# Prompt attention with the queries on the output partitions of the value products

**Profile.** One profiled execution on the slowest core, in us unless ns is written; L12 is line 12 of the kernel. 1 busy time (PEld: TensorE's weight loads), 2 busy tenths in 40 slices (PEclk: granted clock), 3 DMA queues, 4 the chain that ended last, 5 costly groups with the idle time before them and its releaser, 6 DMA issues.

```text
span 2918.9 us, 51689 instructions
## 1 busy us (share of the span) xinstructions
PE 2754.1 (94%) x20531; PEld 2534.9 (87%) x20531; DVE 1662.4 (57%) x2687; ACT 991.2 (34%) x1715; POOL 206.4 (7%) x298
## 2 busy tenths in 40 slices
PE   7999999999999799999999999999978866999999
PEld 7999998787887699999977999999955545999999
DVE  7848753545453687585522433345568843685783
ACT  5525432121212354253213221223235522452451
POOL 0000012212121000000001000000010023000000
PEclk9999999999999899999989999999979988999999
DMA  3222232424242322222335222232140045222222
GB/s 123 84 99 93 88 116 73 167 73 166 73 166 73 123 95 86 92 92 86 118 112 190 65 84 81 80 95 80 59 159 1 2 145 178 97 86 97 79 87 91
DMA packets 83176, 288.32 MB, mean 99 GB/s; under 512 B 10465, under 2 KB 18721, under 8 KB 82353
## 3 DMA queue, kind: packets, MB, share of 16 engines
q1 hardware_dynamic: 64224, 212.37, 22.6%
q0 software_dynamic: 18768, 73.42, 7.2%
HBM read 260.97 MB, written 33.16 MB: 101 GB/s over the span
## 4 chain that ended last, share of the span: by engine, by line
PE 84%; DVE 7%; issue 3%; DMA 2%; ACT 2%; POOL 1%; POOLq 1%; ACTq 0%; DVEq 0%
PE ps L576 47%; PE ps L697 7%; PE ps L699 7%; PE ps L701 7%; PE ps L1182 4%; DVE att_stats L2269 1%; PE ps L1803 1%; PE ps L1779 1%; DVE probs L2281 1%; PE ps L2171 1%; PE ps L1233 1%; DMA sample_state<-in_state 1%; DVE probs_T L2291 1%; DMA out_state_s<-sample_state 1%; DVE w_low L448 1%
## 5 line engine op out<-in xcount | busy, mean ns | idle before, releaser
L448 DVE TENSOR_TENSOR w_low<-w_staged,w_high 128x1024 fp32r<-128x1024 f32 (+1 forms) x220 | 303.8, 1381 | 410.2 <-ACT w_high L443 400.1
L443 ACT ACTIVATE w_high<-w_staged 128x1024 fp32r<-128x1024 f32 (+1 forms) x220 | 252.7, 1149 | 825.0 <-PE ps L576 687.3
L697 PE MATMUL ps<-xh_s,w_high 128*128 128x288 f32 x912 | 270.1, 296 | 1.9 <-issue 1.9
L699 PE MATMUL ps<-xl_s,w_high 128*128 128x288 f32 x912 | 269.3, 295 | 0.0
L701 PE MATMUL ps<-xh_s,w_low 128*128 128x288 f32 x912 | 268.5, 294 | 0.0
L576 PE MATMUL ps<-hh_s,w_high 128*128 128x288 f32 x1056 | 223.8, 293 | 4.2 <-DVE w_low L448 4.2
L576 PE MATMUL ps<-hl_s,w_high 128*128 128x288 f32 x1056 | 226.6, 295 | 0.0
L576 PE MATMUL ps<-hh_s,w_low 128*128 128x288 f32 x1056 | 224.7, 293 | 0.0
L697 PE MATMUL ps<-t_high,w_high 128*128 128x288 f32 x684 | 201.6, 295 | 0.5 <-DVE w_low L861 0.5
L699 PE MATMUL ps<-t_low,w_high 128*128 128x288 f32 x684 | 201.9, 295 | 0.0
L701 PE MATMUL ps<-t_high,w_low 128*128 128x288 f32 x684 | 201.4, 295 | 0.0
(11 more groups left out here) (442 smaller groups left out, 6373.8 us busy)
## 6 DMA issues: line engine op xcount, KB each, us to landing
w_staged<-in_wa SPq DMA_DIRECT2D x210, 512.0 KB, 3.6
w_staged<-in_wb SPq DMA_DIRECT2D x64, 704.0 KB, 4.0
w_next_pair<-in_wa SPq DMA_DIRECT2D x60, 512.0 KB, 3.7
sample_state<-in_state POOLq DMA_DIRECT2D x32, 512.0 KB, 7.2
out_state_s<-sample_state POOLq DMA_DIRECT2D x32, 512.0 KB, 4.6
cmp_pages<-in_pages_cmp POOLq DMA_DIRECT2D x36, 256.0 KB, 4.8
cmp_pages<-in_pages_cmp SPq DMA_DIRECT2D x28, 256.0 KB, 4.9
k_pages<-in_pages_k SPq DMA_DIRECT2D x32, 128.0 KB, 3.4
```

What stands on the lines that cost most here:

```text
L443: act.activation(wh[:, slot, 0:size], wf[:, slot, 0:size], ACT.Copy).then_inc(hi_ready, 1)
L448: dve.tensor_tensor(wl[:, slot, 0:size], wf[:, slot, 0:size], wh[:, slot, 0:size].bitcast(F32), ALU.subtract).then_inc(lo_ready, 1)
L697: pe.matmul(ps[:, product_bank(p, j), 0:HALF], w_hi[:, cols], x_hi[:, k, :], start=(p in (1, 7, 2) and k == 0), stop=False, skip_group_che ...
L699: pe.matmul(ps[:, product_bank(p, j), 0:HALF], w_hi[:, cols], x_lo[:, k, :], start=False, stop=False, skip_group_check=True)
```

**Timings so far.**

| | us |
|---|---|
| time, median of 3 runs | 2913.97 (2913.48 to 2914.88) |
| profiled execution, own time | 2920.56 |
| span of its profile | 2918.9 |
| TensorE (PE) busy | 2754.1, 94% |
| VectorE (DVE) busy | 1662.4, 57% |
| ScalarE (ACT) busy | 991.2, 34% |
| attention loop, first transposes to last value products | 2168.0 to 2349.9 |

**Computes.**

```python
s_c = einsum('bqghd,bcgd->bqghc', qg, k_c) * scale          # compressed, 31 blocks
p_c = softmax(where(valid_c, s_c, NEG)) * valid_c
o_c = einsum('bqghc,bcgd->bqghd', p_c, v_c)
...
p_s = softmax(where(valid_k, s_s, NEG))                      # selected
o_s = einsum('bqghn,bgqnd->bqghd', p_s, v_s)
...
p_w = softmax(where(valid_w, s_w, NEG))                      # window
o_w = einsum('bqghk,bkgd->bqghd', p_w, v_w)
o = g[..., 0:1] * o_c + g[..., 1:2] * o_s + g[..., 2:3] * o_w
return o.reshape(b, nq, NSA_HEADS * HEAD_DIM)                # 16 heads of 64
```

**Modification.** The probabilities are transposed unscaled, straight behind the exponential. In the value products the operands change places: a transposed probability tile (128 x 128) is stationary and v_tok (64 columns) streams, so that queries lie on the output partitions. Each branch has columns of its own in bank 6 (`branch`), and VectorE brings the branches together in SBUF (`added`): it copies the compressed branch, whose gate is in its probabilities already, then adds each other branch times its gate over its sum, which is now a scalar of each partition. One transpose for each query tile (`turned_out`, 32 in all) puts the sum back with head columns on the partitions, in bank 7, where it is split as before. The split comes three steps later. A few semaphores of the gates are merged. The diff, with its accumulator declaration and semaphore names cut:

```diff
@@ q_pe / q_dve
-            mm.then_inc(gsel_done, 1)
+            mm.then_inc(gate_turned, 1)
...
-            dve.wait_ge(gsel_done, 1)
+            dve.wait_ge(gate_turned, 2)
...
@@ att_pe
+        def branch(slot, g):
+            return ps[:, 6, slot * P + g * DH:slot * P + (g + 1) * DH]
...
             def turned(n):
-                pe.wait_ge(a_p, n + 1)
+                pe.wait_ge(a_exp, n + 1)
...
+            def compressed(t, i):
+                rows = slice(32 * i, 32 * i + 32)
+                for g in range(2):
+                    pe.matmul(branch(2, g), pct[g][rows, t, :], vcr[rows, group(t, g):group(t, g) + DH],
+                              start=True, stop=True, skip_group_check=True)
+
             def values(n):
                 t, i, j = part(n)
+                past(pe, a_d, n)
+                if j == 0:
+                    compressed(t, i)
                 pe.wait_ge(a_ptv, n + 1)
                 pe.wait_ge(a_pta, n + 1)
-                if i == j == 0:
-                    past(pe, a_o, t - 1)
-                def to(g):
-                    return ps[half(g), 6 + t % 2, i * P:(i + 1) * P]
...
-                        pe.matmul(to(g), vcr[rows, group(g):group(g) + DH], pct[g][rows, t, :], start=True,
-                                  stop=False, skip_group_check=True)
-                for k in range(i + 1):
-                    for g in range(2):
-                        c0 = 256 * j + group(g)
-                        mm = pe.matmul(to(g), v_tok[:, k, c0:c0 + DH], prt[:, n % 2, g, k * P:(k + 1) * P],
-                                       start=False, stop=(j == 1 and k == i), skip_group_check=True)
+                for g in range(2):
+                    c0 = 256 * j + group(t, g)
+                    for k in range(i + 1):
+                        mm = pe.matmul(branch(j, g), prt[:, n % 2, g, k * P:(k + 1) * P], v_tok[:, k, c0:c0 + DH],
+                                       start=(k == 0), stop=(k == i), skip_group_check=True)
                 mm.then_inc(a_v, 1)
+
+            def turned_out(ti):
+                t, i = ti // 4, ti % 4
+                pe.wait_ge(a_d, 2 * ti + 2)
+                if i == 0:
+                    past(pe, a_o, t)
+                pe.transpose(ps[:, 7, i * P:(i + 1) * P], acc[:, ti % 2, :], ident).then_inc(a_ot, 1)
...
                 if n:
                     values(n - 1)
+                if n >= 4 and n % 2 == 0:
+                    turned_out(n // 2 - 2)
@@ att_act
             def high(t):
-                act.wait_ge(a_v, 8 * t + 8)
-                act.activation(ah[:, t, 0:PT], ps[:, 6 + t % 2, :], ACT.Copy).then_inc(a_high, 1)
+                act.wait_ge(a_ot, 4 * t + 4)
+                act.activation(ah[:, t, 0:PT], ps[:, 7, :], ACT.Copy).then_inc(a_high, 1)
...
-                if n >= 8 and n % 8 == 0:
+                if n >= 11 and n % 8 == 3:
                     high(n // 8 - 1)
@@ att_dve
-            def scaled(n):
+            def weights(n):
...
-                cv.link(dve.tensor_tensor(ls[:, n % 2, :], ls[:, n % 2, :], gate, ALU.mult))
+                cv.step(dve.tensor_tensor(ls[:, n % 4, :], ls[:, n % 4, :], gate, ALU.mult))
+
+            def added(n):
+                t, i, j = part(n)
+                ti = n // 2
+                cv.wait()
+                dve.wait_ge(a_v, n + 1)
+                past(dve, a_d, n)
+                if j == 0:
+                    past(dve, a_ot, ti - 1)
+                if j == 0:
+                    cv.link(dve.tensor_copy(acc[:, ti % 2, :], ps[:, 6, 2 * P:3 * P]))
                 for g in range(2):
-                    row = pr[:, j, g, 0:P * (i + 1)]
-                    ins = dve.tensor_scalar(row, row, ls[:, n % 2, g:g + 1], None, ALU.mult)
+                    o_ = acc[:, ti % 2, g * DH:(g + 1) * DH]
+                    ins = dve.scalar_tensor_tensor(o_, branch(j, g), ls[:, n % 4, g:g + 1], o_,
+                                                   ALU.mult, ALU.add)
                     if g == 0:
                         cv.step(ins)
                     else:
-                        ins.then_inc(a_p, 1)
+                        ins.then_inc(a_d, 1)
...
                 if n + 1 < N_ATT:
-                    scaled(n + 1)
-                if n >= 8 and n % 8 == 0:
+                    weights(n + 1)
+                if n:
+                    added(n - 1)
+                if n >= 11 and n % 8 == 3:
                     low(n // 8 - 1)
+            added(N_ATT - 1)
             low(KT - 1)
```

More of the change, by code:

```diff
@@ L302, in trunk_program @@
                     sums = sb(s2, "att_sums", [P, 4, 2])
-                    ls = sb(s2, "att_gates", [P, 2, 2])
+                    ls = sb(s2, "att_gates", [P, 4, 2])
+                    acc = sb(s2, "att_o_by_query", [P, 2, P])
                 kw = sb(s, "k_window", [P, 2, WIN])
@@ L2016, in trunk_program @@
         UN, N_Q, I_Q = U0["nsa"], 4, 7
-        gate_ready, gsel_done, gs_ready = sem("gates_ready"), sem("gate_rows_done"), sem("sample_gates_ready")
-        gs_mid, gate_tabs = sem("gates_masked"), sem("gate_tables_in")
+        gate_ready, gs_ready = sem("gates_ready"), sem("sample_gates_ready")
+        gate_tabs = sem("gate_tables_in")
         gate_copied, gate_turned = sem("gate_logits_copied"), sem("gate_logits_turned")
@@ L2112, in q_dve @@
             split_low(dve, UN + 11, 1, UA)
-            dve.wait_ge(gsel_done, 1)
+            dve.wait_ge(gate_turned, 2)
             dve.tensor_tensor(gw[:, :, :], ps[:, 2, 0:384].rearrange("p (b c) -> p b c", b=SB),
-                              sel_m[:, :].unsqueeze(1).to_broadcast([P, SB, 48]), ALU.mult).then_inc(gs_mid, 1)
-            dve.wait_ge(gs_mid, 1)
+                              sel_m[:, :].unsqueeze(1).to_broadcast([P, SB, 48]), ALU.mult).then_inc(gs_ready, 1)
+            dve.wait_ge(gs_ready, 1)
             dve.tensor_reduce(gs[:, :, :], gw[:, :, :].rearrange("p b (h r) -> p b r h", r=3), AX_X, ALU.add
@@ L2127, in trunk_program @@
         m_ready = sem("att_mask_ready")
-        a_s, a_mx, a_exp, a_p, a_t, a_ptv, a_pta, a_v, a_high, a_o = (sem(f"att_{n}") for n in (
-            "scores_done", "max_ready", "exp_done", "probs_ready", "probs_turned", "turned_taken_v",
-            "turned_taken_a", "o_done", "o_high", "o_split"))
+        a_s, a_mx, a_exp, a_t, a_ptv, a_pta, a_v, a_d, a_ot, a_high, a_o = (sem(f"att_{n}") for n in (
+            "scores_done", "max_ready", "exp_done", "probs_turned", "turned_taken_v",
+            "turned_taken_a", "values_done", "branch_added", "o_turned", "o_high", "o_split"))
         N_ATT = 8 * KT
@@ L2172, in turned, with group @@
                 mm.then_inc(a_t, 1)
+            def group(t, g):
+                return (2 * (t // 4) + g) * DH
+            def compressed(t, i):
[3 more added lines that the diff above has]
+                              start=True, stop=True, skip_group_check=True)
             def values(n):
                 t, i, j = part(n)
+                past(pe, a_d, n)
+                if j == 0:
+                    compressed(t, i)
                 pe.wait_ge(a_ptv, n + 1)
                 pe.wait_ge(a_pta, n + 1)
-                if i == j == 0:
-                    past(pe, a_o, t - 1)
-                def to(g):
-                    return ps[half(g), 6 + t % 2, i * P:(i + 1) * P]
[L2184 to L2188, removed]
-                    for g in range(2):
-                        pe.matmul(to(g), vcr[rows, group(g):group(g) + DH], pct[g][rows, t, :], start=True,
-                                  stop=False, skip_group_check=True)
-                for k in range(i + 1):
-                    for g in range(2):
-                        c0 = 256 * j + group(g)
-                        mm = pe.matmul(to(g), v_tok[:, k, c0:c0 + DH], prt[:, n % 2, g, k * P:(k + 1) * P],
-                                       start=False, stop=(j == 1 and k == i), skip_group_check=True)
-                mm.then_inc(a_v, 1)
+                for g in range(2):
[3 more added lines that the diff above has]
+                                       start=(k == 0), stop=(k == i), skip_group_check=True)
+                mm.then_inc(a_v, 1)
+            def turned_out(ti):
[4 more added lines that the diff above has]
+                pe.transpose(ps[:, 7, i * P:(i + 1) * P], acc[:, ti % 2, :], ident).then_inc(a_ot, 1)
             for t in range(KT):
@@ L2222, in att_pe @@
                     values(n - 1)
+                if n >= 4 and n % 2 == 0:
+                    turned_out(n // 2 - 2)
             values(N_ATT - 1)
+            for ti in range(N_ATT // 2 - 2, N_ATT // 2):
+                turned_out(ti)
         def att_act(act, ca):
@@ L2270, in maxima @@
                 dve.tensor_scalar(stat[:, j, 1, :], stat[:, j, 0, :], -SCALE, None, ALU.mult).then_inc(a_mx, 1)
-            def scaled(n):
+            def weights(n):
                 t, i, j = part(n)
                 dve.wait_ge(a_exp, n + 1)
```

(14 more changed lines are left out.)

**Estimate beforehand.** TensorE and VectorE were both taken as nearly full in the loop; TensorE's added 48 us, less about 20 free and 12 hidden, leave 16 us. Forecast 2930 us, range 2911 to 2946.

**Effect.** About level: a run takes 0.48% more time than it did.

| | before | after |
|---|---|---|
| time, median, 20 runs each | 2915.59 us | 2929.55 us |
| ratio after / before | | 1.0048, 95% interval 1.0037 to 1.0059 |
| span of the profile | 2918.9 us | 2933.0 us |

The account below looks back on a forecast made before the run.

Parts of the forecast that it names:

- The load sets the pace whatever streams: Value products in the loop: a 128-column weight load takes 118 ns against 53 ns for 64 columns, regardless of columns streamed.
- The value products gain 640 x 65 ns = 42 us: TensorE in the loop: 640 value products each take 65 ns more with 128-column loads and heads no longer sharing the array.
- The transposes back and the compressed products add 6 us: TensorE: transposes back and compressed products add some 6 us to the value products' 42, making +48 us in all.
- About 20 us are free and 12 more are hidden, so 16 of 48 are left: TensorE in the loop: about 20 us free, 12 of pipeline tails hidden by longer bursts; 16 us excess lengthens the loop.
- VectorE saves only 6 us: VectorE in the loop: loses about 43 us of row scaling, gains 37 us of additions and copies, saving some 6 us.
- the strongest way to the other side: Round trip exponential, scaling, transposes sets the loop's pace; its removal outweighs the loads, which hide: 2905 us; faster 0.18.

**Why the prediction was right.**

The prediction was 2930 us with slower at 0.70; measured were 2929.55 us, 0.48% above the kernel before. The main cause of the slowdown is that the value products of the attention loop load 128 stationary columns instead of 64: with only half of the columns loaded, and the same 64 streamed, a round of the loop (one pair of heads) fell from 24.30 to 21.34 us, where it was 22.81 before the change. Their 640 instructions are busy for 84.5 us instead of 48.9, and TensorE, which had a little room before, had none left: busy for 46.00 of 46 us where it was 40.91. With these products and the small compressed ones turned back the changed kernel took 2899.2 us, 0.9942 of before; with the same products alone turned in the old kernel it took 2936.6 us, 1.0068 of before. One cause, taken away and added by itself, moves the time across the old value both ways.

- *The load sets the pace whatever streams.* Right, though the price was read off a mixed row. The prediction took 118 ns for a 128-column load from ten loads elsewhere in the kernel, before products that stream 2 columns; the first eight of these load 128 columns in 0.97 us, and the last two only 64. From start to start, with the 0.19 us of the last load left out, the eight lie (0.97 - 0.19) / 7 = 111 ns apart, and the sixteen of a wide step in the changed kernel (1.86 - 0.19) / 15 = 111 ns. Streaming 32 columns instead of 64 left this at 112 ns and a round at 24.19 us instead of 24.30 at full clock, while loading 64 queries instead of 128 brought the round down to 21.34. The Trainium skill, in TensorE: Matmul & The Clock Gate, section LDWEIGHTS (loading the stationary operand), has the load time as the number of stationary columns over 1.2 per ns, whatever the rows; by that rule an estimate is 107 and 53 ns. The trace lies some 4 ns above both: 111 ns for 128 columns, and 57 ns for 64 columns loaded one behind the other, as in the kernel with half of the queries. The 53 ns of the kernel before (16 loads in 0.85 us) are not the time of one load: there the loads of the two heads start 7 ns apart, a pair every 109 ns.
- *The value products gain 640 x 65 ns = 42 us.* Too much: 35.6 us of busy time, with a stretch at half the clock in it. In the steady rounds, at full clock, they went from 6.14 to 10.32 us, 52 ns for each of the 80 instructions of a round and 33.5 us over eight rounds.
- *The transposes back and the compressed products add 6 us.* Too little: 15.9 us. The 32 transposes are busy for 9.3 us, or 1.12 a round and 8.9 over eight at full clock. The compressed products rose from 1.74 to 2.61 us a round, 7.0 us over eight. Their two rows by shape hide this, with 27.4 us before and 26.5 after in sum, because before the change the products of the two heads ran at the same time: 13.9 us of the loop had any of them, and 21.4 after.
- *About 20 us are free and 12 more are hidden, so 16 of 48 are left.* The sum is borne out. With 0.3 us a round less for the transposes of the probabilities, the busy times by line rose by 47.0 us over eight rounds, where the prediction had 48; that the two terms above miss by 8.5 and 10 us to opposite sides is luck. TensorE had 22.81 - 20.26 = 2.54 us a round free, 20.4 us in all. Its own busy time rose by 4.04 us a round only, 32.3 in all, so 14.7 us of the 47.0 lie under neighbouring instructions; the prediction had guessed 12. That leaves 47.0 - 20.4 - 14.7 = 11.9 us, the rounds' difference, against 16.
- *VectorE saves only 6 us.* In busy time it saved 3.9 us: 43.7 of scaling against 30.5 of additions and 9.3 of copies; an addition adds 238 ns (30.5 us over 128), not 220. But busy time was the wrong measure for its worth. With the cheap products kept, scaling taken off the rows was worth 2.05 us a round, 16 us in the rounds and 13 in the medians, since the transposes no longer wait for VectorE (22.0 us of TensorE's idle time before). The prediction named this as the strongest way to the other side, at 2905 us, if the loads then hide. The gain is there, but the loads do not hide: the turned products cost 28 us against it, since a TensorE that is busy in every microsecond sets the time, whatever VectorE saves.

So the mechanism was right, and that the median came out within 0.5 us of the forecast is luck in part: the rounds give 4 us less than the sum.

The remainder: +11.9 us are shown in the steady rounds, against 14 in the medians and in the two profiled spans. In the profiled execution the granted clock stayed at 0.50 until about 2175 us, some 9 us into the loop, where before it was back at 1.00 from about 2166, ahead of the loop. The first split of a finished pair into its high and low parts comes 36.9 us after the first transposes; scaled from the kernel with the products turned back (28.9 us at a full clock, round 20.76) it would be 33.8 us, so this costs about 3 us, an estimate. Whether the change brings it about is open: the kernel with the exchange alone and the one with half of the columns streamed, with the same 128-column loads, had the clock at 1.00 from 2162 us, ahead of the loop, and the one with only half the queries loaded was at 0.50 until 2172 us.

The Trainium skill, in TensorEngine Tiling (Array Packing), section When to Use Tiling, advises for a streamed operand of at most 64 columns to exchange the operands and tile by columns, which is the form before the change. The two runs on the exchange bear this out here: undoing that form cost 20 us in the old kernel and 28 in the changed one.

**What to carry to other kernels.**

Price a product by its stationary columns as well as its streamed ones, not by its count or its arithmetic: in fp32, loads of 128 columns followed each other after 111 ns and loads of 64 after 57, with 64 columns streamed behind both, and turning a 64-column operand from stationary to streamed cost 19.5 to 28 us over 640 instructions of value products and 128 of compressed ones. Take such a price from a row of one shape, from start to start: a merged row can hold other shapes, and rows of instructions that run side by side do not add up. When an exchange of operands frees one engine, ask first whether the other has room; here TensorE was at 89% of the loop and a full engine took back more than the freed one gave. The gates and sums applied after the value products were worth 16 us in the rounds by themselves, and 8 behind the turned products, so the two halves of such a change are worth pricing apart.

**What the runs showed of the hardware.**

With the streamed columns halved behind full loads, the granted clock fell to 0.50 inside the loop, in an engine that its records show busy for every microsecond from 2170 us on, ahead of the first fall at 2186 and through all of them: 0.50 in 2192 to 2208, 2224 to 2232 and 2280 to 2288, 1.00 in most of the rest. The executions with the lower mean clock (0.967 to 0.968 against 0.974 and 0.972) took 17 to 20 us longer (2947 against 2930.5 and 2926.9 us in executions of the same kernel), more than the change under study. The changed kernel, at 64 streamed columns, was at 1.00 from 2190 to 2350 in its profile. Busy records thus do not show whether the clock will hold. The Trainium skill, in TensorE: Matmul & The Clock Gate, section HAM oscillation — how this bites in real kernels, puts such drops down to TensorE standing idle between bursts; this trace differs, with TensorE busy in all 8.00 us of the low windows and in the 16 us ahead of the first fall. What sets them off is not settled by these runs: of their profiles only that of the kernel with 32 streamed columns shows the clock at 0.50 inside the steady rounds.
